# A Transformer block on eight cores: projection, attention and merge restated in channel-major form, with attention items of 1024 columns

**Profiler page.** The page is one execution under the profiler, slowest core; times in us unless marked ns, Lnnn a source line. Parts: engine busy times, 40 slices in busy tenths (PEclk is TensorE's granted clock), DMA queues, the critical chain, the costliest instruction groups (busy, mean ns, idle before and its releaser), DMA issues. The chain is left out here.

```text
span 4173.1 us, 74629 instructions; the slowest of 8 cores (4097.6 to 4173.1 us)
## 1 busy us (share of the span) xinstructions
PE 3020.2 (72%) x23860; PEld 1681.8 (40%) x23860; DVE 1358.4 (33%) x3175; ACT 1922.8 (46%) x3446; POOL 1164.6 (28%) x1211
## 2 busy tenths in 40 slices
PE   2288878888887599999989996666644788889500
PEld 0044444444443355555555553333332334444200
DVE  0155555555554110111011103344345212222266
ACT  0034443434343599999999991111111222233232
POOL 1032333332332010111001002333323445555354
PEclk7599999989898799999999997777766989899855
DMA  8622222222222999999999854333316998456687
GB/s 144 126 80 83 85 81 81 88 83 78 91 73 83 196 195 227 205 209 205 225 205 201 211 127 151 125 130 136 132 53 237 278 291 253 139 200 182 252 293 276
DMA packets 300112, 679.16 MB, mean 163 GB/s; under 512 B 171154, under 2 KB 180130, under 8 KB 259746
## 3 DMA queue, kind: packets, MB, share of 16 engines
q0 software_dynamic: 91424, 331.60, 35.0%
q1 hardware_dynamic: 194498, 292.45, 20.9%
q10 hardware_dynamic: 13824, 50.34, 3.6%
HBM read 747.71 MB, written 249.56 MB: 239 GB/s over the span
## 5 line engine op out<-in xcount | busy, mean ns | idle before, releaser
L825 ACT ACTIVATE pTt<-pS 128x512 bf16<-128x512 f32 (+1 forms) x2176 | 1063.8, 709 | 32.9 <-PE pS L789 25.8
L789 PE MATMUL pS<-qta,kta 96*128 96x256 bf16 x4096 | 778.8, 275 | 57.1 <-DMA qta<-QT_d 54.8
L438 PE MATMUL pP<-win,hT 128*128 128x512 bf16 x2816 | 687.5, 398 | 37.6 <-ACT hT L509 23.3
L808 PE MATMUL pO<-vsb,pTt 128*128 128x65 bf16 x8192 | 595.0, 194 | 19.8 <-issue 11.4
L808 PEld LDWEIGHTS pO<-vsb,pTt 128*128 128x128 bf16 x8192 | 426.4, 98 | 385.1 <-issue 345.1
L438 PEld LDWEIGHTS pP<-win,hT 128*128 128x128 bf16 x2816 | 279.2, 103 | 366.8 <-issue 104.3
L741 POOL TENSOR_TENSOR pTt<-pTt,tri_bf 128x128 bf16<-128x128 bf16 x128 | 58.7, 459 | 953.6 <-ACT pTt L825 953.5
L834 DVE TENSOR_TENSOR pTt<-pTt,tri_bf 128x128 bf16<-128x128 bf16 x128 | 28.7, 224 | 907.2 <-ACT pTt L825 907.1
L789 PEld LDWEIGHTS pS<-qta,kta 96*128 96x128 bf16 x4096 | 266.8, 97 | 65.3 <-issue 57.1
L1410 PE MATMUL pG<-wg,xT 128*128 128x512 bf16 x768 | 211.2, 425 | 76.5 <-ACT xT L1435 37.3
L960 ACT CAST h2b<-h 128x1024 bf16<-128x1024 f32 x32 | 33.5, 1045 | 452.8 <-POOL h L1053 452.8
(11 more groups left out here) (244 smaller groups left out, 4575.8 us busy)
## 6 DMA issues: line engine op xcount, KB each, us to landing
WB_d<-cv SPq DMA_DIRECT2D x96, 1024.0 KB, 12.7
Y_d<-ysb SPq DMA_DIRECT2D x96, 512.0 KB
cv<-w_gate POOLq DMA_DIRECT2D x32, 1024.0 KB
cv<-w_up POOLq DMA_DIRECT2D x32, 1024.0 KB
cv<-w_down POOLq DMA_DIRECT2D x32, 1024.0 KB
xt<-x_oth POOLq DMA_DIRECT2D x32, 512.0 KB
xt<-x_own POOLq DMA_DIRECT2D x32, 512.0 KB
GB_d<-sgb SPq DMA_DIRECT2D x32, 512.0 KB
```

The lines of the kernel that those rows point to most:

```text
L438: ins = pe.matmul(pP[u % 3][:, :], lhsT=hT[j][:, kc, :], rhs=win[:, kc, COL[s]:COL[s] + 512], start=(kc == 0), stop=(kc == 7))
L789: ins = pe.matmul(pS[s][:, a * 256:(a + 1) * 256], lhsT=K[:, kt * 128:(kt + 1) * 128], rhs=qs, start=True, stop=True)
L808: pe.matmul(O[q][:, 0:65], lhsT=pTt[s][:, a * 256 + q * 128:a * 256 + (q + 1) * 128], rhs=V[:, 2 * pr + a, :], start=(pr == 0 and a == 0), ...
L825: act.activation(out=pTt[s][:, 0:w], in_=pS[s][:, 0:w], func=AF.Exp).then_inc(*pT_set.one())
```

**Starting point.**

| | us |
| --- | --- |
| median of three runs (lowest, highest) | 4228.21 (4185.62, 4395.74) |
| span of the profiled execution, slowest core | 4173.1 |
| spans of the other cores | 4097.6 to 4156.1 |
| PE busy | 3020.2 (72%) |
| ACT busy | 1922.8 (46%) |
| DVE busy | 1358.4 (33%) |
| POOL busy | 1164.6 (28%) |

**Computes.**

```python
mod = c @ ada_w + ada_b                       # six vectors of 1024: sh1, sc1, g1, sh2, sc2, g2
h = rmsnorm(x, norm1_g) * (1 + sc1) + sh1
p_a, q, k, v, gate_a, gate_b = split(h @ w_in)       # 1024 -> 4608 columns
z = gelu(p_a); u, v_ = z[:512], z[512:]
v_ = layernorm(v_)                                   # then a causal 128x128 mix along time, 4 groups
y_a = (u * (einsum('gts,bnsgc->bntgc', tril(w_spatial), v_) + b_spatial)) @ w_branch_a
q, k = partial_rotary(q, pos), partial_rotary(k, pos)     # 16 of 64 dimensions of each of 8 heads
y_b = moba_attention(q, k, v) @ w_branch_b
merged = sigmoid(gate_a) * y_a + sigmoid(gate_b) * y_b
x = x + g1 * (merged @ w_out)
h = rmsnorm(x, norm2_g) * (1 + sc2) + sh2
x = x + g2 * hierarchical_moe(h, ...)                # router, then silu(h Wg) * (h Wu) @ Wd
return rmsnorm(x, final_norm_g)
```

**Change tried.** Everything up to the routing is rewritten; the experts and the last norm stay but for where two vectors are kept.

- Modulation has no stage of its own. A vector is made as columns, with the weights as stationary operand and one moving column; the first two vectors come before the projection, the other four in sixteen steps between its matmuls.
- The projection goes through 16 groups of 512 tokens, eight own and eight not, and works with channels on partitions. The host passes a transposed copy of x beside x, so no tile is transposed. The rows of x are read only for their sum of squares; the factor is spread over partitions by a matmul with ones. K, Q, U and the gates have weights as stationary operand and 512 tokens as moving operand. Rotary uses one matmul with a permutation. The columns of w_in and the order of keys are arranged on the host. Sigmoid is written with Tanh.
- Head 0 of attention is loaded inside the last group of the projection.
- Attention has 1,072 items of 1,024 columns: four slots of 256 columns, each one key tile times 256 queries (or two diagonal halves of 128). There are three two-bank score buffers, four probability buffers, and PE takes up an item's probabilities three items after its scores. V is now the stationary operand, 64 columns of values beside 64 of ones, and 256 probabilities columns move, so the output comes out with channels on partitions.
- The conversion of expert weights goes from DRAM to DRAM, one piece every 11 items.
- The merge takes the attention's output without transposes, folds g1 and 0.5 into w_out, reads gates in six buffers, and routes from transposed x1 with the second norm folded into the router's weights.

```diff
--- before.py
+++ after.py
...
+    xT_own = din("xT_own", [1024, 4096])
+    xT_oth = din("xT_oth", [1024, 4096])
+    rotT_own = din("rotT_own", [128, 2, 4096])
+    rotT_oth = din("rotT_oth", [128, 2, 4096])
...
+    V_d = dscr("V_d", [8, 128, 64, 64], BF16)
+    QT_d = dscr("QT_d", [4, 128, 4096], BF16)
+    QM_d = dscr("QM_d", [256, 4096], BF16)
+    GA_d = dscr("GA_d", [1024, 4096], F32)
+    GB_d = dscr("GB_d", [1024, 4096], F32)
+    MOD_d = dscr("MOD_d", [32, 128], F32)
     X1_d = dscr("X1_d", [4096, 1024], F32)
...
+        seq = [(0, 0), (0, 1), (0, 2)]
+        for g in range(8):
+            seq.append((1, g))
+            if g + 3 < 8:
+                seq.append((0, g + 3))
...
+            def stats(s, t):
+                return [("SQ", s, t)] if s < NS else []
+
+            def norm(s, kc):
+                return [("N", s, kc)] if s < NS else []
+
+            for t in range(4):
+                steps += stats(0, t)
+            steps += [("RS", 0, 0), ("R", 0, 0)] + [("N", 0, kc) for kc in range(8)]
+            for t in range(4):
+                steps += stats(1, t)
+            steps += [("RS", 1, 0)]
+            for s, (own, g) in enumerate(seq):
+                steps += [("K", s, 0), ("K", s, 1)]
+                if s + 1 < NS:
+                    steps += [("R", s + 1, 0)]
+                steps += [("KP", s, 0)] + norm(s + 1, 0) + [("K", s, 2)] + norm(s + 1, 1) + [("K", s, 3)] + norm(s + 1, 2)
+                for t in range(4):
+                    steps += [("V", s, t)] + stats(s + 2, t) + norm(s + 1, 3 + t)
+                steps += norm(s + 1, 7)
+                if s + 2 < NS:
+                    steps += [("RS", s + 2, 0)]
+                if not own:
+                    continue
+                steps += [("Q", s, 0), ("Q", s, 1), ("QP", s, 0), ("Q", s, 2), ("Q", s, 3)]
+                for t in range(4):
+                    steps += [("VG", s, t)]
+                    if t:
+                        steps += [("VN", s, t - 1)]
+                steps += [("MC", s, 4 + 2 * g), ("VN", s, 3)]
+                for q in range(4):
+                    steps += [("U", s, q)]
+                    if q:
+                        steps += [("SV", s, q - 1)]
+                    steps += [("GT", s, q)]
+                steps += [("GB", s, 0), ("SV", s, 3), ("GB", s, 1), ("MT", s, 0), ("GB", s, 2), ("MT", s, 1), ("GB", s, 3),
+                          ("MT", s, 2), ("GB", s, 4), ("MT", s, 3), ("GB", s, 5), ("MC", s, 5 + 2 * g), ("GB", s, 6), ("GB", s, 7)]
+                if g == 7:
+                    steps += [("MD", s, 0), ("H0", s, 0)]
+                steps += [("GA", s, 0)]
+                for q in range(1, 8):
+                    steps += [("GA", s, q), ("YA", s, q - 1)]
+                steps += [("YA", s, 7)]
+
+
+            ACT_EVAC = ("K", "Q", "VG", "U", "GA", "GB")
+            DVE_EVAC = ("V", "YA", "MC")
...
+                    elif what == "H0":
+                        sp.wait_ge(*kt_st.at(4 * NS))
+                        sp.wait_ge(*v_st.at(NS))
+                        sp.wait_ge(*qm_st.at(16))
+                        sp.wait_ge(*qt_st.at(32))
+                        sp.wait_ge(*pP_full(turn["Q", s, 3] + 1))
+                        for r in range(4):
+                            sp.dma_start(out=kq_flat[r * 16:(r + 1) * 16, 0:8192], in_=KT_d[r, 0:16, :]).then_inc(*kq_here[0].ld())
+                            sp.dma_start(out=kq_flat[r * 16:(r + 1) * 16, 8192:12288], in_=QT_d[r, 0:16, :]).then_inc(*kq_here[0].ld())
+                        sp.dma_start(out=kq_flat[64:96, 8192:12288], in_=QM_d[0:32, :]).then_inc(*kq_here[0].ld())
+                        sp.wait_ge(*pP_full(turn["U", s, 3] + 1))
+                        for t8 in range(4):
+                            sp.dma_start(out=vs_flat.rearrange("p (t c) -> p t c", c=128)[:, t8 * 16:(t8 + 1) * 16, 0:64],
+                                         in_=V_d[0, :, t8 * 16:(t8 + 1) * 16, :]).then_inc(*kq_here[0].ld())
+
...
+                    elif what == "R":
+                        pe.wait_ge(*diag_set(s + 1))
+                        if s >= 1:
+                            pe.wait_ge(*nt_set(8 * s))
+                        for t in range(4):
+                            ins = pe.matmul(pR[:, t * 128:(t + 1) * 128], lhsT=ones_f[:, :], rhs=diag[:, t, :], start=True, stop=True)
+                        ins.then_inc(*pR_full.one())
...
+                    elif what in ("K", "Q"):
+                        if what == "K" and k == 0:
+                            pe.wait_ge(*hT_set(8 * (s + 1)))
+                            if s == 0:
+                                pe.wait_ge(*w_kv.at(1))
+                        if what == "Q" and k == 0 and own_no[s] == 0:
+                            pe.wait_ge(*w_q.at(1))
+                        c0 = (0 if what == "K" else 1024) + k * 128
+                        for kc in range(8):
+                            ins = pe.matmul(p[:, :], lhsT=w_kvq[:, kc, c0:c0 + 128], rhs=hT[s % 2][:, kc, :], start=(kc == 0), stop=(kc == 7))
+                        ins.then_inc(*pP_full.one())
...
+            def proj_act():
+                for st_ in steps:
+                    what, s, k = st_
+                    if what == "SQ":
+                        n = 4 * s + k
+                        act.wait_ge(*xk_here[n % 2].at(n // 2 + 1))
+                        if s >= 2 and k == 0:
+                            act.wait_ge(*var_set(s - 1))
+                        act.activation(out=xk[n % 2][:], in_=xk[n % 2][:], func=AF.Square, accum_out=ss[:, s % 2, k:k + 1]).then_inc(*sq_set.one())
+                    elif what == "N":
+                        n = 8 * s + k
+                        act.wait_ge(*nt_set(n + 1))
+                        if s == 0 and k == 0:
+                            act.wait_ge(*g1_set(1))
+                        if s >= 2 and k == 0:
+                            act.wait_ge(*pP_full(s_end[s - 2] + 1))
+                        act.activation(out=hT[s % 2][:, k, :], in_=nt[n % 2][:], func=AF.Identity, scale=G1C[:, k:k + 1],
+                                       bias=SH1C[:, k:k + 1]).then_inc(*hT_set.one())
...
+                    elif what == "N":
+                        n = 8 * s + k
+                        if k == 0:
+                            dve.wait_ge(*pR_full(s + 1))
+                        if k % 4 == 0:
+                            dve.wait_ge(*xT_here[k // 4].at(s + 1))
                         if n >= 2:
+                            dve.wait_ge(*hT_set(n - 1))
+                        dve.tensor_tensor(out=nt[n % 2][:], in0=pR[:, :], in1=xT[:, k, :], op=ALU.mult).then_inc(*nt_set.one())
...
-            pTt = D2(ph, "pTt", [128, 512], BF16, 4)
-            rden = SB(ph, "rden", [128, 4], F32)
-            pS = [PS(ph, "pS%d" % i, [128, 512], F32) for i in range(4)]
-            pO = [PS(ph, "pO%d" % i, [128, 512], F32) for i in range(4)]
...
+            pTt = m.many("pTt", [128, 1024], BF16, 4)
...
+            pS = [PS(ph, "pSa%d" % i, [128, 1024], F32) for i in range(3)]
+            pO = [PS(ph, "pOa%d" % i, [128, 512], F32) for i in range(2)]
...
+            slots = []
             for h in range(8):
-                for i in range(NPAIR):
-                    for pr in range(2 * i + 2):
-                        items.append((h, i, pr))
-            LA = 3
+                for g in range(8):
+                    rows_ = []
+                    for i in (2 * g, 2 * g + 1):
+                        kt = [kpos(kind, j, t) for j in range(i) for kind in ("oth", "own") for t in range(2)]
+                        kt += [kpos("oth", i, 0), kpos("oth", i, 1), kpos("own", i, 0)]
+                        rows_.append([("F", h, i, k, n == 0, n == len(kt) - 1) for n, k in enumerate(kt)])
+                    slots += rows_[0] + rows_[1][:1] + [("D", h, 2 * g)] + rows_[1][1:]
+            SPI, LA = 4, 3
+            items = [slots[a:a + SPI] for a in range(0, len(slots), SPI)]
...
-                        pool.dma_start(out=cv[u % 4][:], in_=w_src[u % 3][u // 3]).then_inc(*cv_here[u % 4].ld())
+                            pool.wait_ge(*cv_st[u % 4].at(u // 4))
+                        pool.dma_start(out=WB_d[u % 3][(u // 3) * 128:(u // 3 + 1) * 128, :], in_=w_src[u % 3][u // 3]).then_inc(*cv_st[u % 4].ld())
...
-                        sp.wait_ge(*cv_here[u % 4].at(u // 4 + 1))
-                        e_, m_ = u // 3, u % 3
-                        sp.dma_start(out=WB_d[m_][e_ * 128:(e_ + 1) * 128, :], in_=cv[u % 4][:]).then_inc(*wb_st[u % 4].ld())
...
+                for n in range(NI + LA):
+                    if n < NI:
+                        p = pS[n % 3]
+                        if n >= 3:
+                            pe.wait_ge(*pT_set(n - 2))
+                        for a, sl in enumerate(items[n]):
+                            h = sl[1]
+                            K, Q = kqf[h % 2][0:96, 0:8192], kqf[h % 2][0:96, 8192:12288]
```

(143 more changed lines are left out.)

1790 lines of the change are left out of this document (900 added, 890 removed).

**Predicted.** Stages behind barriers, each with its own limit: 900 ahead of attention, 1025 attention (ScalarE and PE near their limits), 310 merge, 1068 routing and experts, sum 3303 us in a profile. Predicted median 3345 us, range 3235 to 3465.

**Effect.** New time over old: 0.843, so faster.

| | before | after |
|---|---|---|
| time, median (range), us | 4227.93 (4185.62 to 4395.74) | 3543.95 (3502.97 to 3566.5) |
| ratio, 95% interval | | 0.843 (0.833 to 0.853) |
| profiled execution: slowest core's span | 4173.1 | 3565.0 |
| spans of the eight cores, after | | 3443.8 to 3565.0 |

A forecast was written before the change was run, and what follows sets the result against it.

The forecast's parts named there:

- PE's about 9 us a tile, with deep buffers: Merge: VectorE's new work some 7 us a tile, PE's about 9; with deep buffers 310 us, 295 less than 605.
- a chain between engines: Merge before, 605 us: engines wait on each other, with PE at clock 0.75 and VectorE busy 230.37 of 590 us.
- the term for everything ahead of attention: Start and projection: 800 us of PE work plus 100 us of start, about 900 us for 1385, 485 less.
- The start was forecast as 100 us beyond the work: Start: waits for 2,048 modulation columns, K and V weights, and 4 MB of x for each of three groups: 100 us.
- With fewer waits the clock should be near 0.97: Projection: PE's granted clock rises from 0.91 to near 0.97, giving 800 us with the transposes dropped.
- The change of stage was taken as free: Projection to attention: the 35 us behind projection was in the 1385 replaced; the 900 us names no term for it.
- Attention was forecast as 1025 us: Attention: ScalarE about 904 ns and PE 915 ns an item, taken as 955 ns; 1025 us for 1,072 items.
- its way to 4300 us: Attention: DRAM-to-DRAM conversion takes over 20 us a piece, 96 pieces make 2000 us; time 4300 us. Slower overall: chance 0.01.
- The forecast of 90 us for attention: Attention: items of 1024 instead of 512 columns, held by ScalarE and PE, take 1025 us, 90 less than 1115.
- Routing and experts were taken as unchanged: Routing and experts: stay at 1068 us.
- The forecast's last addition: Whole kernel: 3303 us in a profile becomes a median of 3345, as before's median lay 55 us above its profiled span.

**Why the prediction was wrong by 199 us and right in direction.**

**The main cause of the gain that is shown by runs is a loop through the norm that the redesign opened.** The stages by PE's first and last matmul (means of eight cores): merge 614 us before and 280 after; start and projection 1392 and 1079; attention 1095 and 1094. Before, a tile of the merge went from PE to VectorE, to GpSimd's addition that gives x1, to the norm, to GpSimd's shift, and from there to PE by two ways: PE transposed the normed tile for the router, and ScalarE cast it in a place of its stream ahead of the copy that PE's next branch needs. A tile took 17.7 us at a granted clock of 0.75. On the kernel before, the transpose of x1 in place of the normed tile, alone, changed nothing that could be measured (4206.69 us, ratio 0.9995 with an interval of 0.9939 to 1.0052): PE's 195 us of waiting for GpSimd became 221 us of waiting for ScalarE. With the cast put a tile later as well, the merge fell to 404 to 409 us, the clock rose to 0.95 and the kernel took 3977.58 us, ratio 0.9509 (0.9383 to 0.9636). Giving GpSimd's additions to VectorE brought only 32 us of merge. So 208 of the merge's 334 us are shown to be the loop; the other 126 weren't separated; the dropped transposes, x1's addition on VectorE and the deeper buffers are what changed besides.

**The other large part, 313 us ahead of attention, is read from the traces; no run undid it.** PE's first projection matmul comes at 79 us, where it came at 190, since the modulation has no stage of its own: 111 us. From there to the last one PE's busy time fell from 944 to 795 us, among it the 512 transposes of the tiles, while its idle time stayed (204 and 203): 150 us. And the gap ahead of attention, in which PE waited for head 0's load, went from 54 to 2 us.

**The merge, forecast as 310 us by the step "PE's about 9 us a tile, with deep buffers": right, a little high.** It took 280, 7.8 us a tile, with PE 99.7% busy at clock 1.00. Reading "a chain between engines" from a clock of 0.75 and from VectorE's 230 busy of 590 us was sound, and so was pricing the new stage by its own engines' sums once the chain is gone.

**The step that failed is the term for everything ahead of attention: 900 us forecast, 1079 measured, 179 of the 203 us by which the stages' sum, 3506, exceeds the forecast 3303.** The work was sized right: PE was busy 806 us of it, and 800 were forecast. Its idle time was 272 us, where 100 were allowed. Three things are behind it.

- *The start was forecast as 100 us beyond the work, and it was about 169.* The first own group's matmuls begin at 215 us, behind three groups of 15.4 us of PE work each. In those 215 us the DMA engines were 0.91 busy at 196 GB/s. With the later weights held back, that share stayed 0.90 and the projection ended 9 us sooner; two waits of 24.9 and 28.7 us fell to 7.4 and 9.1, and one of 26.6 came up behind them. So the order of the loads isn't the cause; that their amount is, is argued from the share and not shown by a run.
- *"With fewer waits the clock should be near 0.97" missed.* It was 0.93, and PE was 85% busy from 200 to 1000 us. ScalarE's stream held its passes for the sum of squares between the norm and the evacuations; in that stretch 47 of them waited 66.7 us for loads into two buffers, and what stands behind a pass waits too. PE waited 63.9 us for normed columns and 41.6 for ScalarE's evacuation of K. With the passes moved to where ScalarE has time, these became 25.8 and 1.9, the clock 0.97, and the projection ended 52 us sooner; the kernel took 3501.23 us, ratio 0.8312, whose interval (0.8098 to 0.8527) doesn't part it from the 0.843 of the kernel after. Waits cost twice here: in PE's longer ones the granted clock falls from the upper to the lower of its two levels (2.4 and 1.2 GHz) and the work behind starts at the lower one. A wait of 9.4 us ended at 332 us, and the lower level lasted from 325 to 335. In core 4 this makes 137 us at the lower level between 200 us and the end of the projection, 68 with the passes moved.
- *The change of stage was taken as free.* The last gate's stores stand behind head 0's loads in SyncE's queue, and PE waited 16 us for one of two store buffers. It's one wait, in the trace alone, not undone.

These three make 69 + 52 + 16 = 137 of the 179 us. The other 42 have no cause assigned.

**Attention was forecast as 1025 us, 90 less than its stretch, and took 1094, where it had taken 1095. The rate was right and the idle time was not.** An exponential of 1024 columns was worked out as 904 ns from two other operations of ScalarE, and the trace's median spacing is 904 ns: 969 us for 1,072. Above that the forecast allowed 55 us, and the stage lost 125. On the slowest cores the exponentials' busy time fell from 1063.8 to 990.0 us and the idle time ahead of them rose from 32.9 to 109.9, so all that the larger items saved came back as idle time. What is known of it:

- The conversion of the experts' weights takes 28 to 38 us: with the pieces stored from a constant tile, so neither read nor converted, attention took 1056 us and the DMA share fell from 0.89 to 0.47. The forecast had this as its way to 4300 us at over 20 us a piece, and gave the likely case nothing for it. The Trainium skill, "DMA: Bandwidth & Descriptors", section "Issuing engines are not separate DMA queues", says that DMAs from several engines run on the same 16 DMA engines and interleave. By that rule the conversion and the loads of K, V and Q share one capacity, and the run without the conversion agrees, with its 28 to 38 us.
- PE waited 49 us in the first 100 us for VectorE's mask, behind VectorE's work on late loads. Moving that work to a later item took the wait away there and changed nothing of the stage (1093 us): waits of 19.0 and 17.3 us appeared further on. It is a matter of loads, and its price as such stays open.
- PE waited 28.5 us in 18 pieces of at most 3.5 for VectorE's division. The reciprocal of 64x256 takes 1755 ns, where the multiplication of the same shape takes 422. The forecast had no term for VectorE in attention. The Trainium skill, "VectorE: DVE Perf Modes", section "First, the fixed hardware budget", describes the reciprocal as an iterative divide with a repeat count of 8. The trace agrees in that it is far dearer than the multiplication, 4.2 times.

These waits overlap with ScalarE's buffers in part, so they can't be added up to 125.

**The size of the item, after which the change is named, is worth about 37 us of attention.** With items of 512 columns in the new kernel, cores 4 to 7 took 1117 to 1139 us where they take 1076 to 1102. The forecast of 90 us for attention rested on ScalarE's saved fixed part of 2,176 instructions. ScalarE's busy time over the stage did fall, from 1057 to 989 us, 68 less, but its idle time rose by 26 to 35 on the three cores read: with larger items in three buffers it waits more for PE. So nearly half of the saved fixed part was given back as a wait. The new attention with items of 512 columns, 1127 us on these cores, is 32 us longer than the old one, 1095: the item's gain and the loss by the rest of the redesign cancel.

**Routing and experts were taken as unchanged, 1068 us, and took 1051**, which narrowed the miss by 17. The forecast's last addition is off as well: the 55 us by which the median of before lay above its profile would make 3358 of 3303, and 3345 stands there, so 42 were added. The median stands 38 us over the stages' sum.

**What to carry to other kernels.**

A wait is shown under the name of the last releaser, and in a loop with two ways back to the same engine, cutting one changes the name and not the time. So draw the loop through every engine's fixed order, and cut all of its ways, before you judge a link by its run. Work that is taken off the busiest engine is a gain only if nothing else comes up behind it: here attention's 74 us came back as idle time. A stage that is rewritten should be summed as work at the rate of its busiest engine plus the loads that no work can hide, by bytes at the rate that the trace shows. Work that waits for a load belongs at the place in an in-order stream where nothing urgent stands behind it.

**What was not expected of the hardware.**

- A conversion from f32 to bf16 by a DMA from DRAM to DRAM, 96 pieces in attention, kept the DMA engines 0.89 busy at 124 GB/s counted; the old way, load and store through the core's memory, had 0.95 at 207 GB/s. Three fifths of the counted bytes, nearly the same share. With the pieces stored from a constant tile the share was 0.47 at 130 GB/s.
- VectorE's RECIPROCAL of 64x256 f32 out of PSUM takes 1755 ns, 6.9 ns a column, and its TENSOR_TENSOR of the same shape 422 ns.
- ScalarE's exponentials out of PSUM started at a median distance of 477 ns with 512 columns and 904 with 1024; an estimate from the two is a fixed part of about 50 ns for one (2 times 477 less 904).
- With the same instructions, PE's busy time in the merge of the kernel before fell from 372 to 304 us when its waits were shortened and its granted clock went from 0.75 to 0.95.
